# Bias and row maximum in one VectorE instruction, and softmax maps combined before normalisation

### Which function is being tuned?

```python
s = jnp.einsum('bqhcd,bkhcd->bchqk', qb, k).astype(jnp.float32) * scale
s = jnp.where(visible, s + bias, NEG_INF)
p = jax.nn.softmax(s, axis=-1)
a = (p[:, 0] - lam * p[:, 1]).astype(v.dtype)
o = jnp.einsum('bhqk,bkhe->bqhe', a, v)
```

### Which lines change?

Bias addition and row maximum become one `tensor_tensor_reduce`, which writes the negated biased scores to PSUM and their minimum, the negated row maximum, to a column; for odd heads, whose bias lies in two pieces, the minimum of the near 256 columns is the start value of the far 768. The exponential takes `scale=-1.0`. Instead of scaling map 1 by -lam/rowsum1 and then combining it with map 0 by 1/rowsum0, VectorE computes one ratio, -lam*rowsum0/rowsum1, and adds map 1 times that ratio to map 0 in a single pass. The factor 1/rowsum0 is applied to both halves of the attention output, by ScalarE and VectorE, as they leave PSUM.

```diff
--- before.py
+++ after.py
@@ -50,6 +50,7 @@
 SUB_EPS = 1e-5
 LAMBDA_INIT = 0.8 - 0.6 * math.exp(0.0)
 NEG = -1e30
+MOST = 3e38
 REL = 3 * P - 1
 BUCKETS = 32
 FAR = 15
@@ -389,6 +390,8 @@
         lam_sum = sb("lam_sum", [P, 4])
         neg_lam = sb("neg_lam", [P, 1])
         neg_max = sb("neg_max", [P, 2, 2])
+        near_max = sb("near_max", [P, 2])
+        ratio = sb("ratio", [P, 1])
         row_sum = sb("row_sum", [P, 2, 2])
         coef = sb("coef", [P, 2, 2])
         ssq_2 = sb("ssq_2", [P, NG + 1])
@@ -478,10 +481,9 @@
         d_lo = sem("d_lo")
         scores_full = sem("scores_full")
         biased = sem("biased")
-        max_ready = sem("max_ready")
         exp_ready = sem("exp_ready")
         coef_ready = sem("coef_ready")
-        scaled_1 = sem("scaled_1")
+        ratio_ready = sem("ratio_ready")
         probs_ready = sem("probs_ready")
         pt_full = sem("pt_full")
         pt_hi = sem("pt_hi")
@@ -725,8 +727,8 @@
                         .then_inc(lin_free["act"], 1)
                 elif kind == "exp":
                     h, m = item[1], item[2]
-                    act.wait_ge(max_ready, 2 * h + 2 - m)
-                    act.activation(probs[:, m], scores[:, m], ACT.Exp, bias=neg_max[:, h % 2, m:m + 1],
+                    act.wait_ge(biased, 4 * h + 4 - 2 * m)
+                    act.activation(probs[:, m], scores[:, m], ACT.Exp, scale=-1.0, bias=neg_max[:, h % 2, m:m + 1],
                                    accum_out=row_sum[:, h % 2, m:m + 1]).then_inc(exp_ready, 1)
                 elif kind == "PT":
 
@@ -738,7 +740,8 @@
                 elif kind == "AV":
                     h = item[1]
                     act.wait_ge(av_full, h + 1)
-                    act.activation(o_part[:, :], av_ps[:, P:2 * P], ACT.Copy).then_inc(o_part_ready, 1)
+                    act.wait_ge(coef_ready, 2 * h + 2)
+                    act.activation(o_part[:, :], av_ps[:, P:2 * P], ACT.Copy, scale=coef[:, h % 2, 0:1]).then_inc(o_part_ready, 1)
                     act.wait_ge(o_ready, h + 1)
                     if h:
                         act.wait_ge(o_squared, h)
@@ -905,13 +908,16 @@
                     dve.wait_ge(near_in[h % 2], 48 * (h // 2 + 1))
                     dve.wait_ge(scores_full, h + 1)
                     for i, m in enumerate((1, 0)):
+                        lowest = neg_max[:, h % 2, m:m + 1]
                         if h % 2 == 0:
-                            dve.tensor_tensor(scores[:, m], scores[:, m], bias[:, 0:S], ALU.add).then_inc(biased, 2)
+                            dve.tensor_tensor_reduce(scores[:, m], scores[:, m], bias[:, 0:S], -1.0, MOST, ALU.add, ALU.min, lowest)\
+                                .then_inc(biased, 2)
                         else:
-                            dve.tensor_tensor(scores[:, m, 0:2 * P], scores[:, m, 0:2 * P], bias[:, S:], ALU.add).then_inc(biased, 1)
-                            dve.tensor_tensor(scores[:, m, 2 * P:], scores[:, m, 2 * P:], bias[:, 2 * P:S], ALU.add).then_inc(biased, 1)
-                        dve.wait_ge(biased, 4 * h + 2 * i + 2)
-                        dve.tensor_reduce(neg_max[:, h % 2, m:m + 1], scores[:, m], AX.X, ALU.max, negate=True).then_inc(max_ready, 1)
+                            dve.tensor_tensor_reduce(scores[:, m, 0:2 * P], scores[:, m, 0:2 * P], bias[:, S:], -1.0, MOST, ALU.add, ALU.min,
+                                                     near_max[:, m:m + 1]).then_inc(biased, 1)
+                            dve.wait_ge(biased, 4 * h + 2 * i + 1)
+                            dve.tensor_tensor_reduce(scores[:, m, 2 * P:], scores[:, m, 2 * P:], bias[:, 2 * P:S], -1.0, near_max[:, m:m + 1],
+                                                     ALU.add, ALU.min, lowest).then_inc(biased, 1)
                 elif kind == "diff":
 
                     h = item[1]
@@ -919,12 +925,11 @@
                     for i, m in enumerate((1, 0)):
                         dve.wait_ge(exp_ready, 2 * h + i + 1)
                         dve.reciprocal(coef[:, b, m:m + 1], row_sum[:, b, m:m + 1]).then_inc(coef_ready, 1)
-                        dve.wait_ge(coef_ready, 2 * h + i + 1)
-                        if m:
-                            dve.tensor_scalar(probs[:, 1], probs[:, 1], coef[:, b, 1:2], neg_lam[:, :], ALU.mult, ALU.mult)\
-                                .then_inc(scaled_1, 1)
-                            dve.wait_ge(scaled_1, h + 1)
-                    dve.scalar_tensor_tensor(probs[:, 0], probs[:, 0], coef[:, b, 0:1], probs[:, 1], ALU.mult, ALU.add)\
+                    dve.wait_ge(coef_ready, 2 * h + 2)
+                    dve.scalar_tensor_tensor(ratio[:, :], coef[:, b, 1:2], row_sum[:, b, 0:1], neg_lam[:, :], ALU.mult, ALU.mult)\
+                        .then_inc(ratio_ready, 1)
+                    dve.wait_ge(ratio_ready, h + 1)
+                    dve.scalar_tensor_tensor(probs[:, 0], probs[:, 1], ratio[:, 0:1], probs[:, 0], ALU.mult, ALU.add)\
                         .then_inc(probs_ready, 1)
                 elif kind == "PT":
                     for i in range(2):
@@ -934,7 +939,8 @@
                 elif kind == "AV":
                     h = item[1]
                     dve.wait_ge(o_part_ready, h + 1)
-                    dve.tensor_tensor(o_tok[:, cols(h, P)], av_ps[:, 0:P], o_part[:, :], ALU.add).then_inc(o_ready, 1)
+                    dve.scalar_tensor_tensor(o_tok[:, cols(h, P)], av_ps[:, 0:P], coef[:, h % 2, 0:1], o_part[:, :], ALU.mult, ALU.add)\
+                        .then_inc(o_ready, 1)
                 elif kind == "o_norm":
                     heads, n = slice(*item[1:]), o_norms.index(item) + 1
                     dve.wait_ge(o_std_ready, n)
```

### What did one profiled run look like?

One profiled execution on the slowest core, in us unless ns is written; L12 is line 12 of the kernel. 1 busy time (PEld: TensorE's weight loads), 2 busy tenths in 40 slices (PEclk: granted clock), 3 DMA queues, 4 the chain that ended last, 5 costly groups with the idle time before them and its releaser, 6 DMA issues.

```text
span 505.0 us, 6222 instructions; the slowest of 8 cores (497.3 to 505.0 us)
## 1 busy us (share of the span) xinstructions
PE 424.8 (84%) x2414; PEld 366.2 (73%) x2414; DVE 342.4 (68%) x383; ACT 249.0 (49%) x352; POOL 92.4 (18%) x67
## 2 busy tenths in 40 slices
PE   0999799356989899989999999983777897999985
PEld 0788559355977788878888888873777676877863
DVE  1640557866697686557365555877696789999992
ACT  2536613444593644533334132465655595877831
POOL 1000021000001010101010000002110478269730
PEclk9999969777899999999999999998898988999997
DMA  7986605555671534010121012299978876999101
GB/s 218 328 308 192 229 19 152 175 167 166 202 263 45 175 125 128 11 42 10 43 85 52 0 52 84 85 250 346 388 265 309 285 262 228 323 304 368 47 0 42
DMA packets 25740, 85.53 MB, mean 169 GB/s; under 512 B 4784, under 2 KB 4784, under 8 KB 25712
## 3 DMA queue, kind: packets, MB, share of 16 engines
q1 hardware_dynamic: 22464, 81.27, 48.3%
q0 software_dynamic: 2960, 3.57, 2.8%
q10 hardware_dynamic: 288, 0.30, 0.2%
HBM read 84.50 MB, written 0.57 MB: 168 GB/s over the span
## 4 chain that ended last, share of the span: by engine, by line
PE 49%; DVE 33%; ACT 10%; issue 5%; DMA 2%; POOL 1%; ACTq 0%; SPq 0%; DVEq 0%; POOLq 0%
PE lin_ps L1089 11%; DVE w_lo L790 10%; PE lin_ps L1115 6%; PE lin_ps L1078 6%; ACT w_hi L662 6%; PE s_ps L1193 5%; PE s_ps L1027 4%; PE lin_ps L1027 2%; PE tp_ps L1027 2%; DVE w_lo_map L790 2%; DVE w_lo_gates L790 2%; DMA w_raw<-in_weights 2%; PE lin_ps L1177 2%; PE s_ps L1164 2%; PE s_ps L1137 2%
## 5 line engine op out<-in xcount | busy, mean ns | idle before, releaser
L790 DVE TENSOR_TENSOR w_lo<-w_raw,w_hi 128x1024 fp32r<-128x1024 f32 x73 | 93.8, 1304 | 51.7 <-ACT w_hi L662 51.4
L662 ACT ACTIVATE w_hi<-w_raw 128x1024 fp32r<-128x1024 f32 x79 | 82.4, 1052 | 31.3 <-DMA w_raw<-in_weights 15.7
L1089 PE MATMUL lin_ps<-h_lo,w_hi 128*128 128x512 f32 x128 | 51.8, 404 | 0.0
L1089 PE MATMUL lin_ps<-h_hi,w_hi 128*128 128x512 f32 x128 | 50.6, 396 | 0.0
L1089 PE MATMUL lin_ps<-h_hi,w_lo 128*128 128x512 f32 x128 | 50.5, 395 | 0.0
L709 ACT ACTIVATE k_hi<-k_raw 128x512 fp32r<-128x512 f32 x16 | 10.1, 632 | 67.1 <-DVE k_raw L859 67.1
L617 POOL DMA_DIRECT2D bias<-bias_rows x8 | 5.2, 654 | 174.5 <-DVE s_ps L909 110.9
L1078 PE MATMUL lin_ps<-w_lo,h_hi 128*128 128x256 f32 x128 | 36.8, 287 | 0.0
L1078 PE MATMUL lin_ps<-w_hi,h_hi 128*128 128x256 f32 x128 | 36.2, 283 | 0.0
L1078 PE MATMUL lin_ps<-w_hi,h_lo 128*128 128x256 f32 x128 | 36.2, 283 | 0.0
L729 ACT ACTIVATE probs<-s_ps,neg_max 128x1024 f32<-128x1024 f32 x16 | 17.8, 1109 | 28.7 <-DVE neg_max L914 28.7
(11 more groups left out here) (289 smaller groups left out, 1169.7 us busy)
## 6 DMA issues: line engine op xcount, KB each, us to landing
w_raw<-in_weights SPq DMA_DIRECT2D x92, 512.0 KB, 5.3
w_raw_map<-in_weights SPq DMA_DIRECT2D x12, 512.0 KB, 7.0
x_raw<-in_x_t SPq DMA_DIRECT2D x8, 512.0 KB, 14.1
w_raw_end<-in_weights SPq DMA_DIRECT2D x8, 512.0 KB, 6.1
w_raw_own<-in_weights SPq DMA_DIRECT2D x8, 512.0 KB, 8.2
x_two<-in_x SPq DMA_DIRECT2D x4, 512.0 KB, 14.0
scale_bc<-in_weights SPq DMA_DIRECT2D x3, 512.0 KB, 7.4
probs<-in_weights SPq DMA_DIRECT2D x3, 512.0 KB, 8.4
```

Of the source, the lines that this page charges most:

```text
L662: act.activation(unit(u, 0), raw_unit(u), ACT.Copy).then_inc(w_hi_ready, 1)
L790: dve.tensor_tensor(unit(u, 1), raw_unit(u), f32(unit(u, 0)), ALU.subtract).then_inc(w_lo_ready, 1)
L1089: ins = pe.matmul(lin_bank(item), unit(units[0], w)[:, cols(k, P)], h_t[x][:, k, cols(half, HALF)], start=(k, w, x) == (0, 0, 1), stop=(k, ...
```

### What were the times without the change?

| what | before |
|---|---|
| time, median of 3 runs | 510.32 us (507.5 to 510.64) |
| time of the profiled execution | 506.8 us |
| its span on the slowest core (cores 497.3 to 505.0) | 505.0 us |
| TensorE matmul busy | 424.8 us (84%) |
| VectorE busy | 342.4 us (68%), 383 instructions |
| ScalarE busy | 249.0 us (49%) |
| granted TensorE clock, mean of that core | 0.944 |
| chain that ended last, by engine | TensorE 49%, VectorE 33%, ScalarE 10% |

### Faster or slower?

Faster: a run takes 1.1% less time than it did.

The changed kernel takes 504.53 us (median of 4 runs, 503.71 to 505.11) against 510.48 us for the kernel before in the same comparison: a ratio of 0.9885, 95% interval 0.9849 to 0.9921. Run again beside the kernel before on a chip, with 10 runs of its own, it gave 0.9938 (0.9896 to 0.9980), some 3.2 us. The two intervals, 4.0 to 7.7 us and 1.0 to 5.3 us, overlap. The profiled executions differ by 3.1 us (503.71 against 506.8 us), the spans by 3.2 us.

A forecast was written before the change was run, and what follows sets the result against it. TensorE was taken to bound most of attention, so only its waits for the combined map could shrink: 2.4 us in four short waits and about 2.8 us at the last head, summed as 5 us, giving 505.5 us (500.5 to 510, 8 in 10).

The forecast's parts named there:

- TensorE is the bound through most of attention, and vector time there is slack: Attention: the matmul stream of the next heads' keys and values hides the softmax, so most removed vector work falls into slack.
- The four short waits: TensorE's waits for the combined map other than the last head's: 2.4 us together, should vanish.
- The fused instruction costs what the add costs: VectorE, each head: fused add-and-minimum at 1.23 us, so 3.2 us of vector work goes per head, some 25 us in eight.
- The last head gains about 2.8 us: Last head, scores to map: two maxima and the scaling pass save 3.2 us at most, about 2.8 us after queued splits.
- The waits for the low half of the transposed maps: TensorE's 7.4 us of waits hang on weight splits and transposes the diff leaves alone; nothing counted for them.
- After attention an earlier start carries through: After attention VectorE and TensorE are full, so an earlier start should mostly carry through; busy DMA may eat a part.
- The forecast of 5 us and 505.5 us: Whole kernel: four short waits of 2.4 us plus about 2.8 us at the last head, giving 505.5 us.
- The feared fused instruction of 3.5 us: Fused instruction takes 3.5 us, not 2.45; each score pair adds 2.1 us, about 516 us; slower by over 1%: 0.07.

### Why was the prediction right, and where its sum was not?

**The main cause.** The kernel became faster because the combined maps of the heads reach TensorE earlier in the places where it waited for them, not because VectorE has 21.8 us less to do. TensorE's waits for the combined map fell from 10.1 to 5.5 us, and from the first score matmul to the end the kernel took 345.7 to 346.0 us instead of 348.9. With 16.5 us of useless vector work added to the changed kernel where no map waits for it (in heads 0 to 5), that time stayed at 346.0 us.

**TensorE is the bound through most of attention, and vector time there is slack: right.** The run with the added vector work shows it: 15.5 us more VectorE busy time within 150 to 365 us, TensorE's busy time 196.62 us with and without it.

**The four short waits, 2.4 us together, vanish: right but for 0.3 us.** They were 0.8, 0.2, 1.0 and 0.4 us at heads 0, 1, 2 and 6; after the change 0.3 us is left, at head 2. From the first scores to head 7's scores a core takes 185.9 instead of 187.9 us. Either part did most of this alone: 1.3 us with only the bias and the maximum fused, 1.7 us with only the maps combined before normalisation.

**The fused instruction costs what the add costs, 1.23 us, and 25 us of vector work goes: slightly off.** It costs 1.25 us, and 0.14 us more for a second instruction that reads the minimum out. In odd heads, with two pieces, a map takes 1.75 us (0.45, 0.13, 1.03 and 0.14) where the two adds and the maximum took 2.60 us. VectorE lost 21.8 us. The Trainium skill, in "VectorE: DVE Perf Modes", section "Two Vector instructions with no wait between them", says that an operation which also writes out its accumulator is two instructions. This trace agrees: a read of 0.13 to 0.14 us stands behind each of the fused ones.

**The last head gains about 2.8 us: the step that was mis-sized.** From head 7's last score matmul to its combining pass the kernel took 11.8 to 12.1 us instead of 13.1, so 1.0 to 1.3 us. The bias and the maximum fused alone gave 1.0, the maps combined before normalisation alone 0.7. ScalarE's list around that head shows where the second maximum's share went. Before:

```profile
340.95 1.11 ACT L729 ACTIVATE probs<-s_ps,neg_max 128x1024 f32<-128x1024 f32 x1 [2.07 <-DVE neg_max L914]
...
342.06 1.05 ACT L662 ACTIVATE w_hi_key<-w_raw 128x1024 fp32r<-128x1024 f32 x1
343.00 1.05 ACT L662 ACTIVATE w_hi_key<-w_raw_end 128x1024 fp32r<-128x1024 f32 x1
343.95 1.10 ACT L729 ACTIVATE probs<-s_ps,neg_max 128x1024 f32<-128x1024 f32 x1
```

After:

```profile
337.96 1.12 ACT L731 ACTIVATE probs<-s_ps,neg_max 128x1024 f32<-128x1024 f32 x1 [1.53 <-DVE neg_max L919]
...
339.06 1.05 ACT L664 ACTIVATE w_hi_key<-w_raw 128x1024 fp32r<-128x1024 f32 x1
340.38 1.06 ACT L664 ACTIVATE w_hi_key<-w_raw_end 128x1024 fp32r<-128x1024 f32 x1 [0.26 <-PE lin_ps L1121]
341.34 1.10 ACT L731 ACTIVATE probs<-s_ps,neg_max 128x1024 f32<-128x1024 f32 x1
```

The second exponential has no wait of its own in either list: it stands behind the first one and two weight splits. Counted from VectorE's first bias instruction (338.36 us before, 336.31 us after), the first exponential starts at 2.59 and now 1.65 us, the second at 5.59 and now 5.03 us. Only the first maximum's saving of 0.94 us can reach it, and some 0.4 us of that is lost, 0.26 us of it in a wait for TensorE ahead of the second split. From the second exponential to the combining pass it takes 7.07 us before and 6.15 us after, most of it other splits on ScalarE and VectorE that stand ahead in both lists; the 0.9 us are the scaling pass that became a ratio (0.7) and a shorter split. VectorE's list, before:

```profile
349.98 0.81 DVE L924 TENSOR_SCALAR probs<-probs,coef,neg_lam 128x1024 f32<-128x1024 f32 x1
...
351.02 1.28 DVE L927 SCALAR_TENSOR_TENSOR probs<-probs,coef 128x1024 f32<-128x1024 f32 x1
```

After:

```profile
347.23 0.22 DVE L929 SCALAR_TENSOR_TENSOR ratio<-coef,row_sum,neg_lam 128x1 f32<-128x1 f32 x1
347.49 1.28 DVE L932 SCALAR_TENSOR_TENSOR probs<-probs,ratio 128x1024 f32<-128x1024 f32 x1
```

TensorE was slower around the last scores: there the granted clock of the changed kernel's core fell, where before it was 1.00 until 348 us:

```profile
333.00:336.00 3.00, 1.21 (x8) 0.63 (x6) 1.65 (x7) 1.26 (x3) 0.00 (x0) 0.87 1.02 269
336.00:339.00 3.00, 3.00 (x17) 2.91 (x16) 2.62 (x7) 1.47 (x3) 0.00 (x0) 0.56 0.82 198
```

On three cores of the changed kernel whose clock stayed at 1.00 through these scores (core 3: 1.00 from 327 to 339 us) the stretch took 11.4 us, 1.7 us less than before. So some 1.1 us of the 2.8 us was never there, which is about the second maximum's share, and on the other cores 0.4 to 0.7 us more was lost, on core 5 while its clock was low. The prediction did name the splits of ScalarE and of the pooled projection but took only 0.4 us off for them. TensorE's wait for this map fell by 2.5 us (7.7 to 5.2), close to the 2.8; that is not the gain, since about half of it is TensorE arriving later at the wait.

**The waits for the low half of the transposed maps stay as they are: nearly.** They went from 7.4 to 8.0 us.

**After attention an earlier start carries through: right for the whole change, not for its parts.** The stages after head 7's map take the same time with the full change. With only one part the two stages between that map and the scaling ahead of the MLP took about 2 us longer (10.8 and 33.8 us became 11.6 and 34.8, or 11.7 and 34.9) and used up the lead of 2.3 or 2.4 us, on the cores on which TensorE ran at a mean granted clock of 0.88 instead of 0.93 around head 7. With TensorE kept busy by 18 spare matmuls in its wait for that map, the kernel in which only bias and maximum are fused kept its lead: it was 2.4 us ahead of the kernel before with the same matmuls at that scaling (243.5 against 245.9 us). The Trainium skill, in "TensorE: Matmul & The Clock Gate", section "Part 1: The HAM clock gate", says that the clock is let down or up by how busy the array has been. The trace of the kernel before agrees: TensorE had stood idle since 344.6 us, and its clock (third figure from the end) fell from 1.00 to 0.50.

```profile
345.00:348.00 3.00, 0.00 (x0) 0.00 (x0) 1.88 (x2) 2.52 (x5) 1.72 (x1) 1.00 0.97 345
...
351.00:354.00 3.00, 1.64 (x9) 1.64 (x9) 1.28 (x1) 0.43 (x1) 0.00 (x0) 0.50 1.02 374
```

**The sum and the time.** The forecast of 5 us and 505.5 us met the first comparison, 504.5 us and 5.9 us less. The second comparison gave 3.2 us and the traces 2.9 to 3.2 us, so the sum was some 2 us too large, nearly all of it at the last head. That the first median lay within 1 us of the forecast is in part luck: it had a gain that neither the traces nor the second comparison repeat, and where the rest of it came from stays open. The feared fused instruction of 3.5 us did not come. Its 516 us had no full working either: 2.1 us at each of the five waits would have made about 521 us.

### What carries over to other kernels?

Price a shortened chain at the places where the bounding engine waits for its end, and walk the in-order list of every engine between: a step that stands behind unrelated work in its engine's queue does not start earlier because its input does. Two shortenings that serve the same short waits do not add up (here 1.3 and 1.7 us alone, 2.0 us together). When a change near a long idle stretch of TensorE gives nothing, compare granted clocks core by core before concluding that the saving was hidden, count from a landmark behind the input stage when cores start at different times, and compare stage by stage, so that a faster clock in a later stage is not booked as a gain of the change.

### What did the runs show of the hardware?

One part of the change by itself (bias and maximum fused, maps combined as before) brought head 7's map 2.3 us earlier and moved the stretches in which TensorE's clock was granted at half, so that almost nothing was left: core 6 of that kernel had 0.54 over 346 to 356 us and needed 245.3 us from the first scores to the scaling ahead of the MLP, where its core 0, at 0.93 instead of 0.88 over 330 to 400 us, needed 243.8 us. Adding 18 useless matmuls to the wait at head 7 made that kernel 1.7 us faster up to there (245.2 to 243.5 us), and the kernel before no faster (245.7 to 245.9 us). The last stage took 101.7 to 103.6 us in cores that ran the same instructions; in one profile those two ends had granted clocks of 0.98 and 0.95. The add that also keeps a running minimum ran at nearly the price of the plain add: 1.246 against 1.227 us for 1024 columns from PSUM and SBUF, with 0.14 us more for the read of the minimum.
